# Decoder layer on eight cores: weight copies stored over two uses, norms and fillers reordered, x of the last group loaded into free tiles

## The edit

Five things are changed. (1) A slab's copy is no longer stored on its first use always: by the parity of its row, half of the slabs are stored one use later, and the w_in slabs one use later still; until it is stored a slab is read in float32. (2) The loads of `t5b` and `gfin` are issued later, and the gate matmuls stand two projections later. (3) In the residual stages the norm2 jobs come in other places, all fillers of the w_xo stage go beside its first two token tiles, and none stands between the `ua` matmuls; the last group's cross-attention starts on 384 columns ahead of its fourth norm. (4) x of the last group is loaded early into tiles that are free by then and is added from there. (5) The memory-key projections of the second sequence take no steps of the linear attention.

```diff
@@ -98,15 +99,18 @@
 
     def slab(self, name, c0):
 
+
         n = len(self.slabs)
         key = (name, c0)
+        uses = self.uses.get(key, 0)
+        self.uses[key] = uses + 1
         if name == "w_xkv":
             self.slabs.append((key, -1, False))
-        elif key in self.known:
-            self.slabs.append((key, self.known[key], False))
-        else:
-            self.known[key] = len(self.known)
-            self.slabs.append((key, self.known[key], True))
+            return n
+        row = self.known.setdefault(key, len(self.known))
+        at = row % 2 + (1 if name == "w_in" else 0)
+        self.slabs.append((key, row if uses > at else -1, uses == at))
+        if uses == at:
             self.fresh.add(n)
         return n
 
@@ -194,12 +198,12 @@
         for cb in range(4):
             P.add("kp", bank=P.pool(), frees=("kp.act", "kp.dve"), w=w, c=cb, **a)
             slot(0, 1)
-        if g >= 2:
-            j = P.add("gate", bank=P.pool(), **a)
-            P.release(j.b, ("gm.dve", 2 * j.n + 2))
         w = P.slab("w_in", 1024)
         for t in range(4):
             P.add("vp", bank=P.pool(), frees=("vp.act",), w=w, t=t, **a)
+            if g >= 2 and t == 1:
+                j = P.add("gate", bank=P.pool(), **a)
+                P.release(j.b, ("gm.dve", 2 * j.n + 2))
             slot(0, 1)
         yield
         if g >= 2:
@@ -338,17 +342,25 @@
                     P.release(P.jobs[-1].b, ("vx.act" if mt % 2 == 0 else "vx.dve", n // 2 + 1))
                     slot(1, 1)
 
-    def cross(ci, slot):
+    def cross(ci, slot, late):
+
         b = dict(s=ci // NG, g=ci % NG)
-        hn = P.n_of("norm2")
         w = P.slab("w_xq", 0)
 
         def xq(h):
+            hn = P.n_of("norm2")
             for c2 in range(2):
-                P.add("xq", bank=P.pool(), frees=("xq.act",), w=w, h=h, c=c2, xn=hn, **b)
+                P.add("xq", bank=P.pool(), frees=("xq.act",), w=w, h=h, c=c2, xn=hn if h == 0 else 0, **b)
                 slot(1, 1)
 
-        xq(0)
+        if late:
+            early = [P.add("xa", bank=P.pool(), w=w, c=c2, xn=P.n_of("norm2"), **b) for c2 in range(2)]
+            norm2(1, HC, 3)
+            for j in early:
+                P.add("xq", w=w, c=j.c, b=j.b, xn=P.n_of("norm2"), col=384, **b)
+                P.release(j.b, ("xq.act", P.n_of("xq")))
+        else:
+            xq(0)
         slot(0.5, 0)
         for h in range(4):
             for mt in range(2):
@@ -369,11 +381,13 @@
         for t in range(TT):
             for c in range(2):
                 P.add(kind, bank=P.pool(), frees=(kind + ".dve",), w=ws[c], t=t, c=c, **b)
+                if t == 3:
+                    norm2(gain, HC, 1 + c)
                 if c:
-                    if t >= 2:
-                        norm2(gain, HC, t - 2)
+                    if t == 2:
+                        norm2(gain, HC, 0)
                     norm1(kind, b["s"], b["g"], t)
-                yield
+                yield t
 
     def up(ci, q, slot):
         b = dict(s=ci // NG, g=ci % NG, h=q)
@@ -384,13 +398,13 @@
             if q == 0 and c == 0:
                 for cb in range(3):
                     early.append(P.add("ua", bank=P.pool(), w=w, c=cb, xn=hn, **b))
-                    slot(0.75, 0)
+                    slot(0, 0)
                 norm2(2, HC, 3)
             for cb in range(4):
                 if cb < len(early):
                     P.add("up", w=w, c=c * 4 + cb, b=early[cb].b, xn=hn + 1, col=384, **b)
                     P.release(early[cb].b, ("up.act", P.n_of("up")))
-                    slot(0.25, 1)
+                    slot(1, 1)
                 else:
                     P.add("up", bank=P.pool(), frees=("up.act",), w=w, c=c * 4 + cb, xn=P.n_of("norm2") if q == 0 and c == 0 else 0, **b)
                     slot(1, 1)
@@ -407,7 +421,7 @@
 
     def last_fin(ci):
         P.add("fin", s=ci // NG, g=ci % NG, t=TT - 1)
-        if ci + 1 < ngrp:
+        if ci + 1 < ngrp - 1:
             P.add("xload", s=(ci + 1) // NG, g=(ci + 1) % NG)
 
     def nothing(*_):
@@ -446,7 +460,7 @@
             ws = (P.slab("w_out", 0), P.slab("w_out", 512))
             for _ in residual("op", ws, ci, 1):
                 pass
-            waits = [2, 3]
+            waits = [3]
         else:
             for mt in range(2):
                 norm2(3, HC, mt)
@@ -457,8 +471,9 @@
 
         if i < ngrp:
             project_rest(i, between, (lambda: f.slot(1, 0)) if ci < 0 else (lambda: f.slot(0.5, 0)))
-        while waits:
-            between()
+        if i == ngrp - 1:
+            for t in range(3):
+                P.add("xpre", t=t, at=P.x_last)
         if ci < 0:
             def next_norm(k):
                 if k % 2 == 1:
@@ -469,12 +484,11 @@
             memory_kv(0, f.slot, next_norm)
             f.end_attention()
             continue
-        cross(ci, f.slot)
+        cross(ci, f.slot, bool(waits))
         f.settle()
         ws = (P.slab("w_xo", 0), P.slab("w_xo", 512))
-        for _ in residual("xo", ws, ci, 2):
-            f.slot(1, 0)
-        norm2(2, HC, 2)
+        for t in residual("xo", ws, ci, 2):
+            f.slot(2 if t < 2 else 0, 0)
         kv = i < ngrp and i % NG == 0
         for q in range(4):
             if kv and q == 3:
@@ -488,8 +502,10 @@
                 up(ci, q, f.slot)
             down(ci, q, f.slot)
         if kv:
-            memory_kv(i // NG, f.slot, nothing)
+            memory_kv(i // NG, lambda wa, wl: f.slot(wa, 0), nothing)
         P.totals[i] = f.end()
+        if i == ngrp - 1:
+            P.add("xpre", t=3)
     last_fin(ngrp - 1)
     return P
 
@@ -574,8 +590,10 @@
         x1 = sb("x1", [128, TT, D], F32)
         big = sb("big", [128, 8, G], BF16)
         QTx = sb("QTx", [128, 8, G], BF16)
-        QGT = sb("QGT", [128, 2, G], BF16)
-        KGT = sb("KGT", [128, 2, G], BF16)
+        QKG = sb("QKG", [128, 4, G], BF16)
+        QGT, KGT = QKG[:, 0:2, :], QKG[:, 2:4, :]
+        hA_f = hAC[:, HA, :, :].rearrange("p a b -> p (a b)").bitcast(F32)
+        x_last = [hA_f[:, 0:D], hA_f[:, D:2 * D], xt[:, :], QKG[:, :, :].rearrange("p a b -> p (a b)").bitcast(F32)]
         VGtok = sb("VGtok", [128, 4, 512], BF16)
         glrT = sb("glrT", [32, G], BF16)
         PT = sb("PT", [128, 3, G], BF16)
@@ -744,13 +762,16 @@
                                 e.wait_ge(S["gf.dve"], (gi + 1) * 4)
                         i = e.matmul(bank[:, :], mixT[:, k, tsl], wk[:, k, :], start=k == 0, stop=k == 7)
                     i.then_inc(S["op.pe"], 1)
-                elif j.kind == "xq":
-                    if j.h == 0:
+                elif j.kind in ("xa", "xq"):
+                    if j.xn:
                         e.wait_ge(S["norm2.dve"], j.xn)
                     cb = (j.h % 2) * 2 + j.c
+                    c0, c1 = (0, 384) if j.kind == "xa" else (j.col, 512)
                     for k in range(8):
-                        i = e.matmul(bank[:, :], wk[:, k, cb * 128:(cb + 1) * 128], hAC[:, HC, k, :], start=k == 0, stop=k == 7)
-                    i.then_inc(S["xq.pe"], 1)
+                        i = e.matmul(bank[:, c0:c1], wk[:, k, cb * 128:(cb + 1) * 128], hAC[:, HC, k, c0:c1],
+                                     start=k == 0, stop=k == 7)
+                    if j.kind == "xq":
+                        i.then_inc(S["xq.pe"], 1)
                 elif j.kind == "xs":
                     e.wait_ge(S["xq.act"], 2 * (j.n // 2 + 1))
                     if j.h == 0 and j.g == 0:
@@ -1079,7 +1100,11 @@
                         e.wait_ge(S["dn.dve"], j.n - 7)
                     e.wait_ge(S[j.kind + ".pe"], j.n + 1)
                     xs = x1[:, j.t, j.c * 512:(j.c + 1) * 512]
-                    e.tensor_tensor(xs, bank[:, :], xs, ALU.add).then_inc(S[j.kind + ".dve"], 1)
+                    xr = xs
+                    if j.kind == "op" and gi == NG * nseq - 1:
+                        e.wait_ge(S["out%d" % j.t], 16 * gi)
+                        xr = x_last[j.t][:, j.c * 512:(j.c + 1) * 512]
+                    e.tensor_tensor(xs, bank[:, :], xr, ALU.add).then_inc(S[j.kind + ".dve"], 1)
                 elif j.kind == "xv":
                     e.wait_ge(S["xl.act"], j.n // 2 + 1)
                     e.wait_ge(S["xv.pe"], j.n + 1)
@@ -1113,9 +1138,19 @@
                             e.wait_ge(S["out%d" % t], 16 * gi)
                         t0 = j.g * G + t * 128
                         e.dma_start(out=x1[:, t, :], in_=x_d[j.s, t0:t0 + 128, :]).then_inc(S["x1_%d" % t], 16)
-                    if gi == 0:
-                        e.dma_start(out=t5b[:].rearrange("p a b -> p (a b)"), in_=t5_d).then_inc(S["t5in"], 16)
-                        e.dma_start(out=gfin[:], in_=gfin_d).then_inc(S["gfin"], 16)
+                elif j.kind == "kp" and j.n == 0:
+                    e.dma_start(out=t5b[:].rearrange("p a b -> p (a b)"), in_=t5_d).then_inc(S["t5in"], 16)
+                elif j.kind == "rp" and j.n == 0:
```

(17 more changed lines are left out.)

## The program it belongs to

```python
# x (16, 2048, 1024) f32, mem (16, 256, 1024) f32
h = rms_norm(x, norm_mix)
proj = h @ w_in                                   # 1024 x 3088
qa, ka, va, qg, kg, vg, glr, rg = split(proj)
o_a = moba_attention(qa, ka, va, rp_table)        # 8 heads of 64: own block of 256, causal, and top 3 past blocks
log_a = log_sigmoid(glr @ w_gate_up + b_gate) / 16
o_g = gla_chunked(qg, kg, vg, log_a)              # 4 heads, gated linear attention
o_g = rms_norm(o_g, g_norm) * silu(rg)
x = x + concat(o_a, o_g) @ w_out
h = rms_norm(x, norm_xattn); m = rms_norm(mem, norm_mem)
qx = h @ w_xq; kx, vx = split(m @ w_xkv)          # 4 heads of 256, 256 memory keys
x = x + (softmax(qx kx^T / 16) vx) @ w_xo
h = rms_norm(x, norm_mlp)
x = x + square(relu(h @ w_up)) @ w_down           # 1024 -> 4096 -> 1024
return rms_norm(x, norm_final)
```

## Where the time went without the edit

| | value |
|---|---|
| time of the profiled execution | 2365.66 us |
| its span (slowest core; all cores 2343.1 to 2364.1) | 2364.1 us |
| PE busy | 2101.6 us (89%) |
| DVE, ACT busy | 1079.4 us (46%), 1053.0 us (45%) |
| mean granted TensorE clock of the slowest core | 0.965 |
| chain that ended last | PE 69%, DMA 9%, ACT 8%, DVE 6%, issue 6% |
| DMA share, 0 to 59 us, 59 to 118, 118 to 177 | 1.04, 0.98, 0.39 |
| DMA share, 295 to 355 us, 355 to 500, 500 to 800 | 1.02, 0.91, 0.37 |
| copies stored (wcopy<-sb_wsl) | 28 of 1024 KB, 9.6 us from issue to landing |
| slab loads: from wcopy; from w_up and w_down in float32 | 5.4 us; 17.7 and 21.0 us to landing |
| norm2's scaling eviction (L963, DVE) | x100, mean 1218 ns |
| x1 loads (sb_x<-x) | 32 of 512 KB, 10.4 us to landing |

### One profiled run, no edit

The page is one execution under the profiler, slowest core; times in us unless marked ns, Lnnn a source line. Parts: engine busy times, 40 slices in busy tenths (PEclk is TensorE's granted clock), DMA queues, the critical chain, the costliest instruction groups (busy, mean ns, idle before and its releaser), DMA issues.

```text
span 2364.1 us, 36183 instructions; the slowest of 8 cores (2343.1 to 2364.1 us)
## 1 busy us (share of the span) xinstructions
PE 2101.6 (89%) x10752; PEld 1013.3 (43%) x10960; DVE 1079.4 (46%) x2074; ACT 1053.0 (45%) x2233; POOL 144.8 (6%) x247
## 2 busy tenths in 40 slices
PE   4769887899999989999799798999899997998798
PEld 2334343444444434444344444444444443444343
DVE  4354443544455334553455335554445533444333
ACT  2443533336444455453433354443644445544312
POOL 2000000000000000000000000000000000000000
PEclk9879999999999999999899899999999999999899
DMA  9937899852335313254144822345233531324233
GB/s 209 166 97 150 172 193 201 211 200 77 121 116 196 135 54 125 99 183 147 64 147 135 243 108 99 129 141 204 82 116 116 196 126 54 108 90 162 105 130 138
DMA packets 86147, 327.73 MB, mean 139 GB/s; under 512 B 7416, under 2 KB 44680, under 8 KB 57168
## 3 DMA queue, kind: packets, MB, share of 16 engines
q0 software_dynamic: 67024, 243.62, 37.7%
q1 hardware_dynamic: 18944, 81.79, 9.7%
HBM read 317.07 MB, written 46.14 MB: 154 GB/s over the span
## 4 chain that ended last, share of the span: by engine, by line
PE 69%; DMA 9%; ACT 8%; DVE 6%; issue 6%; ACTq 0%; another core or an unknown queue 0%; SPq 0%; DVEq 0%; POOL 0%; POOLq 0%
PE pbank L796 17%; PE pbank L788 16%; PE pbank L633 8%; PE pbank L745 4%; PE pbank L752 4%; PE pbank L637 4%; PE pbank L671 4%; PE pbank L679 4%; PE pbank L780 3%; DMA sb_xt<-x 2%; ACT sb_xn L817 2%; DMA sb_wsl<-w_up 2%; PE pbank L627 1%; ACT sb_PT L860 1%; DVE sb_x L1082 1%
## 5 line engine op out<-in xcount | busy, mean ns | idle before, releaser
L788 PE MATMUL pbank<-sb_hAC,sb_wsl 128*128 128x512 bf16 (+2 forms) x2197 | 488.8, 370 | 63.9 <-DVE sb_hAC L963 48.5
L860 ACT ACTIVATE sb_PT<-pbank 128x512 bf16<-128x512 f32 (+3 forms) x640 | 328.8, 532 | 463.6 <-DVE pbank L1017 359.2
L796 PE MATMUL pbank<-sb_wsl,sb_big 128*128 128x512 bf16 x2005 | 475.9, 382 | 19.7 <-DVE sb_big L1090 8.8
L1082 DVE TENSOR_TENSOR sb_x<-pbank,sb_x 128x512 f32<-128x512 f32 x384 | 260.8, 688 | 268.5 <-PE pbank L796 182.1
L788 PEld LDWEIGHTS pbank<-sb_hAC,sb_wsl 128*128 128x128 bf16 x2240 | 212.6, 100 | 294.1 <-issue 85.4
L796 PEld LDWEIGHTS pbank<-sb_wsl,sb_big 128*128 128x128 bf16 x2048 | 199.1, 98 | 255.4 <-issue 30.0
L1090 DVE TENSOR_TENSOR sb_big<-sb_rtmp 128x512 bf16<-128x512 bf16 x256 | 108.5, 425 | 312.4 <-ACT sb_rtmp L919 311.1
L633 PE MATMUL pbank<-sb_hAC,sb_wsl 128*128 128x512 bf16 x1002 | 232.9, 386 | 13.0 <-DMA sb_wsl<-w_in 9.2
L919 ACT ACTIVATE sb_rtmp<-pbank 128x512 bf16<-128x512 f32 x256 | 151.0, 596 | 192.0 <-PE pbank L788 188.9
L679 PE MATMUL pbank<-sb_PT,sb_VA 128*128 128x512 bf16 (+3 forms) x597 | 207.4, 349 | 27.1 <-ACT sb_PT L860 26.6
L671 PE MATMUL pbank<-sb_QTx,sb_KTx 73*128 73x512 bf16 (+3 forms) x640 | 225.3, 355 | 5.3 <-ACT sb_rtmp L919 2.5
(11 more groups left out here) (127 smaller groups left out, 1868.6 us busy)
## 6 DMA issues: line engine op xcount, KB each, us to landing
sb_wsl<-wcopy POOLq DMA_DIRECT2D x196, 1024.0 KB, 5.4
wcopy<-sb_wsl SPq DMA_DIRECT2D x28, 1024.0 KB, 9.6
sb_x<-x SPq DMA_DIRECT2D x32, 512.0 KB, 10.4
out<-sb_x SPq DMA_DIRECT2D x32, 512.0 KB, 4.9
sb_xt<-x SPq DMA_DIRECT2D x28, 512.0 KB, 4.5
sb_wsl<-w_xkv POOLq DMA_DIRECT2D x8, 1024.0 KB, 12.3
sb_wsl<-w_up POOLq DMA_DIRECT2D x8, 1024.0 KB, 17.7
sb_wsl<-w_down POOLq DMA_DIRECT2D x8, 1024.0 KB, 21.0
```

The source lines that it names most:

```text
L788: i = e.matmul(bank[:, c0:c1], wk[:, k, cb * 128:(cb + 1) * 128], hAC[:, HC, k, c0:c1], start=k == 0, stop=k == 7)
L796: i = e.matmul(bank[:, :], big[:, k, tsl], wk[:, k, :], start=k == 0, stop=k == 7)
L860: e.activation(PT[:, j.n % 3, j.c:512], bank[:, j.c:512], AF.Exp).then_inc(S["ex.act"], 1)
L1082: e.tensor_tensor(xs, bank[:, :], xs, ALU.add).then_inc(S[j.kind + ".dve"], 1)
```

## On the chip

Run time went down by 0.7%.

The changed kernel takes 2352.93 us (median; 2346.04 at best) against 2368.85 us (median of five executions): a ratio of 0.993, with a 95% interval of 0.9903 to 0.9956. It is faster by 0.7%, some 16 us, where 41 us were forecast. The profiled execution spans 2329.7 to 2351.4 us over the cores, before 2343.1 to 2364.1.

A forecast was written before the change was run, and what follows sets the result against it. TensorE was taken to bound the kernel, busy for 2101.6 of 2364.1 us. The terms summed to 49 us, less 9 us for denser attention steps, and 2328 us was predicted, with a range of 2298 to 2360 us.

The forecast's parts named there:

- the start of the MLP: Up-projection waits for norm2's eviction, 48.5 us in all, should shrink to some 1.8 us a time: about 19 us won.
- the gate: Gate matmuls wait four times for the key sums, 8.5 us; two projections later they should not: 7 us won.
- the first 160 us: TensorE's waits there for norms (31.7 us) and w_in slabs (14.0 us) should lose a third, no w_in copy being stored: 14 us.
- the last stage: VectorE's 8.6 us wait for x1 and the norms' 10.0 us hold on TensorE should shrink: 9 us won.
- the second stage's transfers: Float32 loads returning in the second stage should about balance the stores it loses: 0 us.
- attention steps packed more densely: Deduction of 9 us: attention steps packed more densely elsewhere then wait for their exponentials.
- The forecast's premise that only idle time can be won: Over the whole kernel no matmul is taken away, so only TensorE's idle time, 262 us, can be won.
- The forecast's way to a slower kernel: Stage two's float32 slabs cost TensorE 2 us more each (w_in, half the rest), denser attention 20 us: about 2375 us.

## Afterwards

### Why the change brought 16 us and not 41

The forecast was a sum: 19 us at the start of the MLP, 7 at the gate, 14 in the first 160 us, 9 in the last stage, 0 for the second stage's transfers, and 9 taken off for attention steps packed more densely; that makes 40, and 2328 us was named. The main cause of the smaller outcome is that two parts of the change cost time, and each was told by undoing it alone: with the fillers put back where they were the kernel takes 2334.85 us (0.9874 of before) instead of 2352.93 (0.993), and with the linear-attention steps beside the memory-key projections again 2337.71 us (0.9885). The first difference is clear of noise in the times; the second is in the stretch that holds those projections, while the intervals of the two ratios overlap. A third cost, 12 us in the stage of group 1, came with the new store times and ate half of the 24 us that those won. What the change wins, it wins in the first 450 us (29 us by the stretches), in the last stage (10 us) and in the wait of the gate. A stretch runs from a group's first w_out matmul to the next group's, as the mean of the eight cores.

- The start of the MLP, 19 us less 9. This is the step that failed: 10 us net were forecast, and with norms and fillers both back in their old places the kernel is no slower (2346.75 us, 0.9913). The up-projection's wait for norm2's eviction fell by 15.8 us (48.5 to 32.7), near the 19 forecast. Two things that one forecast term lumped together came apart in the runs. The new order of the norms alone takes 14.9 us off that wait and puts 9.4 us on norm2's own wait for the norm's first half (33.6 to 43.0), since the transposes now stand closer behind it. Packing the attention steps beside the first two token tiles of w_xo takes 0.8 us off and puts 12.5 us on the attention's wait for its exponentials (27.4 to 39.9), where 9 us had been allowed. Undoing the packing gives back 13 us by the two ratios and 18 us by the two times. In the three steady groups 4, 5 and 6, which the stores don't reach, the norms' order gains 5.6 us (810.6 with norms and fillers in their old places, 805.0 with the fillers alone there) and the packing loses 9.6 (814.6 in the changed kernel), so that both together lose 4 us. Fillers exist to keep the softmax's ScalarE work covered by matmuls; with two of them in a row, TensorE waited for ScalarE more often (43 times instead of 31).
- The memory keys. The forecast has no term for them, which puts their change at nothing without a reason. The stretch that holds them grew from 287.8 to 294.5 us, and undoing that one line makes it 285.1. The steps had been running in the shadow of float32 weight loads. Taken out, they cost time in the MLP ahead, whose matmuls take 148.8 us instead of 137.1, and TensorE waits 9.7 us for the w_xkv slabs instead of 10.9 us for a norm. Over this stretch its gaps are 6.5 us longer (38.2 and 31.7), and it spends 3.5 us more at the half clock (28.2 and 24.7).
- The transfers of the second stage, 0. The float32 reads against fewer stores don't balance there: that stretch got 19.2 us shorter, and 15.7 of them come back when all copies are stored on first use. A w_up slab lands in 13.1 us, and in 18.2 with all copies stored on first use. What the forecast didn't look at is the stage after, where w_in slabs are stored on their third use: 12.7 us longer. There the copy store of a w_in slab queues on SyncE behind four output stores and four x1 loads, and goes out 10.4 us after its slab has landed. It holds its ring tile, so the second w_out slab is asked for 4.7 us after the first w_out matmul (11.4 us ahead of it in the kernel before), and is read in float32. With the w_in stores moved a stage earlier it is asked for 8 us ahead and the wait fell from 12.2 to 5.1 us, and with the w_out copy read as well to 1.4, the stretch to the 277 us of before. The Trainium skill, DMA: Bandwidth & Descriptors, section Anatomy of one DMA — SWDGE (gpsimd) path, says that DMA engines don't wait on semaphores and that a semaphore wait is served by the issuing sequencer before dispatch; this trace agrees, with the store issued at 451.44 us, right after the x1 loads whose waits stood ahead of it.
- The first 160 us, 14 us. The way to the first w_out matmul got 10.1 us shorter, and 8.3 of them come back when all copies are stored on first use. The mechanism was right and its reach narrower: the forecast took a third off the waits for norms and w_in slabs together; w_in waits fell from 14.0 to 6.0 us, the norms' waits stayed (31.7 and 31.9 us).
- The gate, 7 us: its wait of 8.5 us became one of 1.2 us at the mask. Right in the wait; what it is worth in time was not tried alone.
- The last stage, 9 us: 202.6 us became 192.3. Right in size; x1 was waited for no more, and the norms' 10.0 us at its start became 0.7 us. How the 10.3 us divide between the early x and the early start of the cross-attention was not tried; with the norms' old order the stage takes 196.7 us.

The forecast's premise that only idle time can be won left out the clock: TensorE's mean time at the half clock fell from 149 to 118 us a core, and half of that difference is 15 us. Of the 19.2 us won in the stretch of group 0 a part is of this kind, as the time at the half clock there fell from 26.9 to 7.7 us.

The forecast's way to a slower kernel was float32 reads in the second stage and dense attention steps costing 20 us. The first didn't come there, the second came at 13 to 18 us. Not explained to the last us is the stretch of group 2, 4.1 us longer; with the fillers back it is 1.0 us shorter than before, so most of it is the packing.

### What to carry to other kernels

Fillers have a rate of their own: when they carry a chain through another engine, spread them evenly and count the wait that each pair in a row adds, before counting the wait that their absence takes away elsewhere. Here fillers beside matmuls that wait for weights were cheap, and moving them out cost 9.4 us; look which stage is starved before taking steps out of it. When a store is put off, follow the in-order queue that issues it at its new place, and ask what tile it holds while it waits behind other jobs' semaphores.

### What the runs showed of the hardware

Small gaps cost more than their length. In group 6 the kernel with packed fillers had 4.0 us more gaps on TensorE and 4.2 us more at the half clock (granted 1.2 instead of 2.4 GHz) than the one with spread fillers, and was 6.3 us longer: the gaps and half of the half-clock time. The Trainium skill, TensorE: Matmul & The Clock Gate, section HAM oscillation, reckons the penalty of throttled time in the same way, as half of it; here the rows agree. They agree in the stretch of group 0 too: with all copies stored on first use it has 10.7 us more gaps and 10.2 us more at the half clock, which makes 15.8 us, and is 15.7 us longer. Over all, mean time at the half clock fell with the change from 149 to 118 us a core, and TensorE's gaps from 232 to 225 us: about 15 us by the clock and 7 by the gaps, more than the 12.7 us by which the mean span fell; where the other 10 us went was not settled. Both traces lack some 200 matmul records on two cores; on the other six the gaps differ by 6.7 us as well, so it is not that.

A weight slab of the same 1024 KB lands in 5.2 us from its bf16 copy and in 13.1 to 16.1 us from float32 (medians of the changed kernel), and the latter took 18.2 to 20.2 us while all stores were under way beside it. The two are not read in the same traffic. At one and the same place, the second w_out slab of group 1 issued 8 us ahead of its first w_out matmul, in two kernels that differ only in when the w_out copies are stored, the slab took 11.6 to 16.2 us from float32 and 8.4 to 12.3 us from its copy over the eight cores. The stage where this counts also varies most: the stretch of group 0 took 265.4 and 271.7 us in two kernels with the same order of work there.
